# A long convolution's first chunk: 21 of 31 taps moved from VectorE to ScalarE and GpSimd

### What is the reference?

```python
zc = z[..., o4:]
glu = zc[..., :D_C] * jax.nn.sigmoid(zc[..., D_C:])
conv_c, new_c = causal_dwconv(glu, prev_c, w_conv_c)      # 31 taps, one weight per channel and tap
y_c = jax.nn.silu(layernorm(conv_c + b_conv_c, g_ln_c, b_ln_c))
```

### What was edited?

In each layer chunk 0 keeps 10 of its taps on VectorE. For the other 21, ScalarE multiplies a shifted slice of `cpad` by the tap's weight into one of four buffers in `ycat`, and GpSimd adds it to `cv`. Fourteen come before GpSimd's nine low parts, then three ahead of the fifth of them, two ahead of the sixth and two ahead of the seventh, on both engines. VectorE adds its own sum to GpSimd's at the end. GpSimd also copies the convolution states, and its stores of two outputs move behind its low parts.

```diff
+TAPS_AT_CHUNK = (6, 4, 4)
+TAPS_AHEAD_OF = {4: 3, 5: 2, 6: 2}
+POOL_TAPS = sum(TAPS_AT_CHUNK) + sum(TAPS_AHEAD_OF.values())
+VECTOR_TAPS = (TAPS_C - POOL_TAPS, TAPS_C, TAPS_C)
...
+        def tap_product(n):
+            return ycat[:, 4 + n % 4, 0:SEQ]
...
-                pool.wait_ge(S["glu"], 2 * CC)
-                pool.dma_start(c_prompt[l], cpad[:, :, SEQ:SEQ + TAPS_C - 1]).then_inc(stored, 16)
-                pool.dma_start(c_sample[l], xc[:, :, :, :]).then_inc(stored, 16)
-
-                for i in POOL_LOW[l]:
+                pool.wait_ge(loaded, 48 * (l + 1))
+                nc.gpsimd.tensor_copy(xa[:, :, :, 0:TAPS_A - 1], sta[:, :, :, :]).then_inc(states_copied, 1)
+                nc.gpsimd.tensor_copy(xc[:, :, :, 0:TAPS_C - 1], stc[:, :, :, :]).then_inc(states_copied, 1)
+                taps_made = [0]
+                def some_taps(n):
+                    for _ in range(n):
+                        n = POOL_TAPS * l + taps_made[0]
+                        pool.wait_ge(tap_products, n + 1)
+                        if taps_made[0]:
+                            pool.wait_ge(pool_step, n)
+                            i = nc.gpsimd.tensor_tensor(cv[:, 0, 0:SEQ], cv[:, 0, 0:SEQ], tap_product(n), ALU.add)
+                        else:
+                            i = nc.gpsimd.tensor_copy(cv[:, 0, 0:SEQ], tap_product(n))
+                        i.then_inc(pool_step, 1)
+                        taps_made[0] += 1
+                some_taps(sum(TAPS_AT_CHUNK))
+                for n, i in enumerate(POOL_LOW[l]):
+                    some_taps(TAPS_AHEAD_OF.get(n, 0))
                     pool.wait_ge(dense["hi"], i + 1)
...
+                pool.wait_ge(S["glu"], 2 * CC)
+                pool.dma_start(c_prompt[l], cpad[:, :, SEQ:SEQ + TAPS_C - 1]).then_inc(stored, 16)
+                pool.dma_start(c_sample[l], xc[:, :, :, :]).then_inc(stored, 16)
...
+            def tap_products_upto(l, n):
+                for n in range(products[0], POOL_TAPS * l + n):
+                    if n >= 4:
+                        act.wait_ge(pool_step, n - 3)
+                    k = TAPS_C - POOL_TAPS + n % POOL_TAPS
+                    nc.scalar.activation(tap_product(n), cpad[:, 0, k:k + SEQ], ACT.Copy,
+                                         scale=col(l, "w_conv_c", k)).then_inc(tap_products, 1)
+                    products[0] += 1
             def high_upto(n, S=dense):
                 for i in range(done_hi[0], n):
+                    for l, low in enumerate(POOL_LOW if S is dense else ()):
+                        if i in low:
+                            tap_products_upto(l, sum(TAPS_AT_CHUNK) + sum(
+                                v for m, v in TAPS_AHEAD_OF.items() if m <= i - low[0]))
...
                 for c in range(CC):
+                    if c:
+                        tap_products_upto(l, sum(TAPS_AT_CHUNK[:c + 1]))
                     high_upto(dense_quarters(B["zc"] + 2 * c + 1))
...
+                        act.wait_ge(S["glu"], 1)
+                        tap_products_upto(l, TAPS_AT_CHUNK[0])
                         continue
...
-                def states():
-                    dve.wait_ge(loaded[l], 48)
-                    if l:
-                        dve.wait_ge(tails, l)
-                    nc.vector.tensor_copy(xa[:, :, :, 0:TAPS_A - 1], sta[:, :, :, :])
-                    link(nc.vector.tensor_copy(xc[:, :, :, 0:TAPS_C - 1], stc[:, :, :, :]))
...
-                        open_chunks = [c for c in range(chunks) if taps_done[c] < TAPS_C]
+                        open_chunks = [c for c in range(chunks) if taps_done[c] < VECTOR_TAPS[c]]
...
                 some_taps(TAPS_C * CC)
+                dve.wait_ge(pool_step, POOL_TAPS * (l + 1))
+                dve.wait_ge(dve_step, last[0])
+                last[0] = tick(nc.vector.tensor_tensor(cv[:, 0, 0:SEQ], cv[:, 0, 0:SEQ], bank[6][:, 0:SEQ], ALU.add))
                 sample_taps()
```

More of the change, by code:

```diff
@@ L290, in build @@
         ones_ready = sem("ones_ready")
-        loaded = [sem(f"layer_inputs_loaded_{l}") for l in range(DEPTH)]
+        loaded = sem("layer_inputs_loaded")
+        states_copied, tap_products, pool_step = (sem(n) for n in ("states_copied", "tap_products", "pool_step"))
         par_loaded = sem("parameters_loaded")
@@ L359, in layer_inputs @@
                 sp.dma_start(sta[:, :, :, :], state_in[l, :, 0:NST_A].rearrange(
-                    "p (c b k) -> p c b k", c=CA, b=NB)).then_inc(loaded[l], 16)
+                    "p (c b k) -> p c b k", c=CA, b=NB)).then_inc(loaded, 16)
                 sp.dma_start(stc[:, :, :, :], state_in[l, :, NST_A:NST_A + NST_C].rearrange(
-                    "p (c b k) -> p c b k", c=CC, b=NB)).then_inc(loaded[l], 16)
-                sp.dma_start(pe_in[:, :, :], p_in[l]).then_inc(loaded[l], 16)
+                    "p (c b k) -> p c b k", c=CC, b=NB)).then_inc(loaded, 16)
+                sp.dma_start(pe_in[:, :, :], p_in[l]).then_inc(loaded, 16)
             def load(slot, pos, landed=landed):
@@ L491, in _ @@
                     ins.then_inc(dense["lo"], 1)
+                assert taps_made[0] == POOL_TAPS
+                pool.wait_ge(S["glu"], 2 * CC)
+                pool.dma_start(c_prompt[l], cpad[:, :, SEQ:SEQ + TAPS_C - 1]).then_inc(stored, 16)
+                pool.dma_start(c_sample[l], xc[:, :, :, :]).then_inc(stored, 16)
                 pool.wait_ge(S["ln_b"], CB)
@@ L869, in _ @@
                 project(B["zab"] + N_ZAB - 1, 1, *normed)
-                pe.wait_ge(loaded[l], 48)
+                pe.wait_ge(loaded, 48 * (l + 1))
                 def embed(k, n):
@@ L1046, in _ @@
             done_hi = [0]
+            products = [0]
+            def tap_products_upto(l, n):
[6 more added lines that the diff above has]
+                    products[0] += 1
             def high_upto(n, S=dense):
                 for i in range(done_hi[0], n):
+                    for l, low in enumerate(POOL_LOW if S is dense else ()):
+                        if i in low:
+                            tap_products_upto(l, sum(TAPS_AT_CHUNK) + sum(
+                                v for m, v in TAPS_AHEAD_OF.items() if m <= i - low[0]))
                     q = SPLIT_Q[i] if S is dense else (PRE_MOE + N_EXP * UNIT_SLOTS) * QUARTERS + i
@@ L1575, in some_taps @@
                         src, acc = cpad[:, c, k:k + SEQ], bank[6 + c // 2][:, c % 2 * SEQ:(c % 2 + 1) * SEQ]
-                        dst = cv[:, c, 0:SEQ] if k == TAPS_C - 1 else acc
+                        dst = cv[:, c, 0:SEQ] if c and k == TAPS_C - 1 else acc
                         if k == 0:
@@ L1587, in _ @@
                     if c == 0:
-                        states()
+                        if l:
+                            dve.wait_ge(tails, l)
                         nc.vector.tensor_tensor(sq[:, 0:KD - 2, :], gz_tile[:, :, :], rstd[:, :].unsqueeze(1).to_broadcast(
@@ L1614, in sample_taps @@
                 def sample_taps():
+                    dve.wait_ge(states_copied, 2 * (l + 1))
                     pv = pp[:, :, :].rearrange("p c t -> p (c t)")[:, 0:CC * NB * TAPS_C].rearrange(
```

### What did one profiled run look like?

The page is one execution under the profiler, slowest core; times in us unless marked ns, Lnnn a source line. Parts: engine busy times, 40 slices in busy tenths (PEclk is TensorE's granted clock), DMA queues, the critical chain, the costliest instruction groups (busy, mean ns, idle before and its releaser), DMA issues.

```text
span 1070.5 us, 16669 instructions
## 1 busy us (share of the span) xinstructions
PE 1049.4 (98%) x6027; PEld 919.3 (86%) x6027; DVE 888.7 (83%) x1293; ACT 704.1 (66%) x902; POOL 86.1 (8%) x92
## 2 busy tenths in 40 slices
PE   9999999999999999999999999999999999999997
PEld 7898999999998897788888888888888888888786
DVE  5988866566777998569989899898999998999776
ACT  3437544344454247468888888888888888888665
POOL 1440000000000350000000000100001000002000
PEclk9999999999999999999999999999999999999999
DMA  8623555555444442449999999999999999999911
GB/s 336 236 80 121 208 207 209 182 191 190 158 157 158 174 158 80 158 171 390 366 373 387 363 412 354 385 395 353 408 356 377 398 354 397 377 368 408 379 74 41
DMA packets 24343, 291.52 MB, mean 272 GB/s; under 512 B 3176, under 2 KB 3208, under 8 KB 7520
## 3 DMA queue, kind: packets, MB, share of 16 engines
q1 hardware_dynamic: 21184, 280.32, 68.4%
q0 software_dynamic: 3104, 10.46, 2.8%
HBM read 283.98 MB, written 6.79 MB: 272 GB/s over the span
## 4 chain that ended last, share of the span: by engine, by line
PE 89%; DVE 5%; DMA 3%; ACT 2%; issue 1%; POOL 0%; SPq 0%; DVEq 0%; ACTq 0%
PE bank L714 15%; PE bank L718 15%; PE bank L717 15%; PE bank L765 9%; PE bank L789 9%; PE bank L792 9%; PE bank L793 9%; DMA ring<-wstream 3%; PE bank L805 2%; PE bank L648 1%; DVE wlo L1399 1%; DVE bank L1582 1%; ACT whi L965 1%; PE bank L632 1%; PE bank L613 1%
## 5 line engine op out<-in xcount | busy, mean ns | idle before, releaser
L1399 DVE TENSOR_TENSOR wlo<-ring,whi 128x1024 fp32r<-128x1024 f32 x382 | 457.1, 1221 | 46.7 <-ACT whi L965 35.8
L965 ACT ACTIVATE whi<-ring 128x1024 fp32r<-128x1024 f32 x384 | 404.0, 1059 | 83.7 <-PE bank L714 68.2
L714 PE MATMUL bank<-whi,gh_hi 128*128 128x512 f32 x512 | 204.6, 400 | 0.2 <-DVE wlo L1399 0.2
L718 PE MATMUL bank<-whi,gh_lo 128*128 128x512 f32 x512 | 199.8, 390 | 0.0
L717 PE MATMUL bank<-wlo,gh_hi 128*128 128x512 f32 x512 | 199.5, 390 | 0.0
L789 PE MATMUL bank<-gh_hi,whi 128*128 128x264 f32 x624 | 181.0, 290 | 3.8 <-DVE gh_lo L1802 1.9
L792 PE MATMUL bank<-gh_lo,whi 128*128 128x264 f32 x624 | 177.1, 284 | 0.0
L793 PE MATMUL bank<-gh_hi,wlo 128*128 128x264 f32 x624 | 177.1, 284 | 0.0
L1061 ACT ACTIVATE whi<-ring 128x1024 fp32r<-128x1024 f32 x107 | 112.0, 1049 | 29.4 <-PE bank L789 29.2
L789 PEld LDWEIGHTS bank<-gh_hi,whi 128*128 128x128 f32 x624 | 117.8, 189 | 5.2 <-issue 2.8
L792 PEld LDWEIGHTS bank<-gh_lo,whi 128*128 128x128 f32 x624 | 117.9, 189 | 0.6
(11 more groups left out here) (290 smaller groups left out, 1355.1 us busy)
## 6 DMA issues: line engine op xcount, KB each, us to landing
ring<-wstream SPq DMA_DIRECT2D x130, 2048.0 KB, 8.7
y_rows<-work POOLq DMA_DIRECT2D x7, 512.0 KB, 8.3
ring<-wstream SPq DMA_DIRECT2D x1, 1536.0 KB, 10.2
h<-x_in SPq DMA_DIRECT2D x2, 528.0 KB, 4.1
par<-par_in SPq DMA_DIRECT2D x2, 494.5 KB, 6.8
y_out<-work SPq DMA_DIRECT2D x2, 396.0 KB, 2.4
c_sample<-xc POOLq DMA_DIRECT2D x2, 372.0 KB, 3.6
stc<-state_in SPq DMA_DIRECT2D x2, 360.0 KB, 9.5
```

The source lines that it names most:

```text
L714: mm = pe.matmul(out[:, :], xh, whi[:, pos, cols_], start=(k == 0), stop=False)
L718: mm = pe.matmul(out[:, :], xl, whi[:, pos, cols_], start=False, stop=(k == last))
L965: nc.scalar.activation(halves(whi[:, q % SPLITS, :]), unit_quarter(q), ACT.Copy).then_inc(S["hi"], 1)
L1399: v.tensor_tensor(halves(wlo[:, q % SPLITS, :]), unit_quarter(q), halves(whi[:, q % SPLITS, :].bitcast(F32)), ALU.subtract).then_inc(S["lo ...
```

### How fast was the old version?

| | |
|---|---|
| time, median of 3 runs | 1072.76 us (1070.52 to 1072.92) |
| the profiled execution's own time | 1072.07 us |
| its span | 1070.5 us |
| TensorE busy | 1049.4 us (98%) |
| VectorE busy | 888.7 us (83%) |
| ScalarE busy | 704.1 us (66%) |
| GpSimd busy | 86.1 us (8%) |
| taps on VectorE (line 1582), in the 40 slices of the span | slices 2, 3 and 14, 15 (about 20 to 70 and 345 to 397 us) |
| one tap, 128x256 | 482 ns mean, 174 into PSUM and 6 into `cv` |
| granted TensorE clock | 0.996 of full |

### What did the forecast say?

TensorE was taken to bound the kernel, busy 1049 of 1070.5 us. Layer 0 (2.7 + 1.0 - 0.8 = 2.9) and layer 1 (1.3 + 1.0 - 0.8 = 1.5) gave 4.4 us slower, 1077.0 us, range 1071.0 to 1081.0.

### Faster or slower?

Run time went up by 1.0%.

| | before | after |
|---|---|---|
| median | 1071.66 us (4 runs, 1070.52 to 1072.92) | 1082.44 us (4 runs, 1080.57 to 1085.50) |
| ratio, 95% interval | | 1.0100 [1.0083, 1.0117] |
| span of the profiled execution | 1070.5 us | 1079.0 us |
| VectorE / ScalarE / GpSimd busy | 888.7 / 704.1 / 86.1 us | 888.0 / 722.9 / 123.0 us |

The change makes the kernel 10.8 us slower, against 4.4 us forecast; the time lies above the stated range. VectorE has 42 taps of 0.48 us fewer, and is as busy as before.

What follows compares the result with a forecast made beforehand.

Steps and rivals of the forecast that it cites:

- TensorE bounds the kernel, and waits there for the low part of the sixth quarter: Mid-projection: TensorE, busy 1049 of 1070.5 us, waits for GpSimd's low part of the sixth quarter, 1.6 us in layer 1.
- 0.8 us of TensorE time per layer is gained: Second average over `cv`: of about 11 us VectorE time freed per layer, only 0.8 us of TensorE time was credited.
- In layer 1 VectorE reaches the centring 1.4 us earlier: Ahead of layer 1's centring two taps and the copies go, about 1.4 us earlier, leaving about 1.3 us of product cost.
- Five products cost 2.75 us in the series: ScalarE: three products ahead of the fifth quarter, two ahead of the sixth, about 0.55 us each, 2.75 us in sequence.
- Two adds ahead of the seventh quarter cost 1.0 us: GpSimd: two adds of 0.65 to 0.75 us bring the seventh 4.0 us after the sixth; TensorE needs 2.9: 1.0 us per layer.
- 2.9 forecast: Layer 0's net loss: 2.7 us for products plus 1.0 for adds less 0.8 gained, 2.9 us.
- 1.5 forecast: Layer 1's net loss: 1.3 us for products plus 1.0 for adds less 0.8 gained, 1.5 us.
- The strongest case for the other side: Earlier centring lets products fall wholly into ScalarE's 2.93 us idle time; TensorE's wait for the sixth quarter goes: 1069 us.

### Why was the prediction right in direction and wrong in size?

**The main cause.** The added work stands in a series that sets when TensorE can start its sixth split quarter of the last nine: VectorE centres mixer B's rows, ScalarE squares, rounds, finds the root, scales them and rounds the sixth quarter, GpSimd makes its low part. The complete kernel loses 10.8 us (1071.66 to 1082.44 us, ratio 1.0100 [1.0083, 1.0117]). Left without any tap on ScalarE and GpSimd (the state copies on GpSimd and its later stores kept) it took 1070.59 us, with the 14 early taps alone 1074.12 us, with the seven late ones alone 1079.14 us: 3.5 us and 8.5 us, together 12.0 us, against 11.9 us for all (1082.44 less 1070.59; the kernel before measured 1071.66 us beside the one and 1072.44 us beside the others, so this sum is good to about 1 us). Read from the table load behind the layer norm's second average in layer 1 the same shares are 3.2 and 7.9 of 11.4 us. So about 70% of the cost comes with the seven late taps. With these moved ahead of the series and nothing left out the kernel took 1076.95 us: 5.5 us, about half of the cost, is their place.

**"TensorE bounds the kernel, and waits there for the low part of the sixth quarter": right.** Its wait for GpSimd's low parts grew from 0.3 to 4.9 us in layer 0 and from 1.6 to 4.3 us in layer 1. The three adds ahead of the fifth quarter's low part made TensorE wait for that one too, 1.8 us in each layer.

**"0.8 us of TensorE time per layer is gained": wrong.** With no tap on the other engines at all, VectorE reached the end of the convolution, sample tokens included, at 71.38 us instead of 71.54 us, and the layer's second average over `cv` came 0.2 us earlier. VectorE was idle for 4.09 us there, waiting for TensorE, and then its products for the sample tokens, three operations, took 3.93 instead of 1.06 us, because they now run beside GpSimd's low parts. The work saved was no longer the last to end. The median of that kernel lies 1.9 us under before (interval of the ratio 0.9970 to 0.9995); the trace puts 0.4 us of it in this stage, and the rest is not explained.

**"In layer 1 VectorE reaches the centring 1.4 us earlier": wrong, the step that failed worst.** For layer 0 the sum held no change of it at all. It came 1.85 us later in layer 0 and 1.95 us later in layer 1, counted from the layer's start. Two effects that were not in the sum undo the saving. First, VectorE takes a tap alternately from the chunks that are open; chunk 0 is now used up at ten taps, and taps in one chunk take 0.52 us each instead of 0.41 (six in 3.10 instead of 2.44 us, also with nothing added on the other engines). Together with a wait of 0.55 us for a sigmoid, which the two missing taps had covered, that cancelled the whole saving: without the other engines' taps the centring stood at 48.79 us, before at 48.60 us. Second, GpSimd's early adds slow three operations of VectorE by 1.67 us together (2.42 to 3.09, 0.43 to 0.91, 0.17 to 0.69 us); with the 14 early taps alone ScalarE's square behind the centring came 1.5 us later than without them.

The slowed operations read two tensors in SBUF, and the taps, which read one and PSUM, kept their 0.52 us. The Trainium skill, SBUF — State Buffer, § Who interferes with whom, says that "A DVE instruction with two SBUF inputs contends with a GpSimd instruction that reads SBUF". By that rule the trace agrees: in the complete kernel 0.71 us became 1.65 us beside a low part, and the low part took 2.69 instead of 2.5 us (with the late adds alone 1.68 and 3.19 us).

The kernel before shows the effect too, in a row that the prediction did not use: VectorE's step ahead of the scaling, two inputs in SBUF, takes 1.27 us beside a low part of GpSimd (51.00 to 56.03 us), and the same instruction 0.43 us without one.

```profile
55.05 1.27 DVE L1525 SCALAR_TENSOR_TENSOR rstd<-rstd,root 128x264 f32<-128x264 f32 x1
...
78.86 0.43 DVE L1525 SCALAR_TENSOR_TENSOR rstd<-rstd,root 128x264 f32<-128x264 f32 x1
```

**"Five products cost 2.75 us in the series": the mechanism was right, the term too large.** Three products take 1.29 us and two 0.89 us, 0.43 to 0.45 us each and not 0.55; overlaps counted, the rounding of the sixth quarter moves by 2.0 us in the complete kernel. With ScalarE's seven late products alone, and no adds, it moved by only 1.0 us in layer 0: the later root let VectorE's next step run after the low part and not beside it. That kernel took 1074.49 us, 3.9 us more than without products by the medians of two chips, 2.7 us by the table load of layer 1.

**"Two adds ahead of the seventh quarter cost 1.0 us": the wait was right, its price too high, and it is not all that late adds cost.** An add took 0.80 us, against 0.65 to 0.75 us, and TensorE waits 0.91 us for the seventh quarter in layer 1. But not all of the wait reaches the average: from the start of the sixth quarter to the table load the kernel with only GpSimd's seven late adds took 0.5 us longer in layer 0 and 0.3 us in layer 1 than the one without taps. Not forecast was that the three adds ahead of the fifth low part push it beside VectorE's scaling of the centred rows, 0.71 to 1.65 us in the series. With the late adds alone the kernel took 1074.45 us, also 3.9 us more than without by the medians of two chips (3.0 us by the table load).

**Nothing forecast a fall of TensorE's clock.** After an idle time of 3.1 us it ran at 0.50 of its clock from 67.4 to 70.8 us in layer 0 of the complete kernel. The sixth quarter itself took 1.5 us longer: the operation of VectorE that waits for its end came 6.5 us later than before where the quarter had started 4.95 us later. The wait for the seventh quarter, 0.93 us with the seven late taps alone and full clock, is gone in return. From the start of the sixth quarter to the table load it took 17.57 us here and 16.54 us there, so the clock costs 1.0 us. In layer 1 the fall came one quarter earlier and ended ahead of another wait, where it costs next to nothing. With the seven late taps alone the same wait cost nothing more in layer 0 and 1.2 to 1.3 us in layer 1. The Trainium skill, TensorE: Matmul & The Clock Gate, § What's actually happening, has these two levels, 1.2 GHz idle and 2.4 GHz busy; the trace agrees (0.50 and 1.00).

In the trace layer 0 adds up so: centring 1.85, three products 1.2, VectorE's slowed scaling 0.94, two products 0.8, adds and rest 0.16, together 4.95 us at the start of the sixth quarter; adds ahead of the seventh 0.5, clock 1.0, less 0.35 gained between there and the table load: 6.15 us measured, 2.9 forecast. Layer 1 from its own start: 1.95, 1.2, 0.94, 0.8 and 0.23, together 5.12 us; adds ahead of the seventh 0.3, less 0.15 gained: 5.26 us. As 0.34 us of the first layer's loss had been made up by then, 4.92 us are added, 1.5 forecast.

The strongest case for the other side, that the products fall wholly into ScalarE's 2.93 us of idle time ahead of the square, needed an earlier centring and fell with it: that idle time is 2.93 us after too, and the products stand behind it.

### What carries over to other kernels?

Work taken from a busy engine is worth only what the last wait in that stretch gives back (here 0.2 us per layer for 21 taps); work given to idle engines costs what it adds to the series that another engine waits for, so look for a place behind or ahead of the series, as with the seven taps that cost 5.5 us less when made early. Before counting a lighter engine as earlier, check what its operations will run beside, and whether dependent operations still alternate; a row of the trace before in which the two engines already overlap (here 1.27 against 0.43 us) shows the price. An engine that is idle on average is not free: its operations can slow a neighbour's.

### What did the runs show of the hardware?

- VectorE's operations with two SBUF inputs take up to four times as long beside GpSimd's: 128x8 from 0.17 to 0.70 us, 128x264 from 0.43 to 1.27 us (in the kernel before), 128x256 from 0.42 to 0.91 us, 128x528 from 0.71 to 1.65 us, three of 128x248 from 1.06 to 3.93 us. Those with one input in PSUM did not (0.42 to 0.43 us).
- GpSimd's adds of 128x256 follow each other in 0.80 us ahead of a low part (two in 1.60 us) and in 0.99 us on average in the early 13 (12.84 us), for whose products ScalarE waits for free buffers; a copy of that size takes 0.40 us.
- The same idle time of TensorE, 3.12 us, was followed by full clock once and by half clock once in one execution. In the complete kernel a wait of 1.79 us was followed by full clock in layer 0 and one of 1.80 us by half clock in layer 1; a fall was also seen behind a wait of 2.5 us. Half clock makes its matmuls of 128x264 follow each other in 0.22 instead of 0.12 us.
